# Latent heads: maxima reduced bank by bank, and the next head's keys and first maxima one slot earlier

## The edit

In the latent heads each maxima step gets two reductions, one for each bank, into a small tile of its own (`two`); the second matmul's bank is waited for apart from the first's; after the fourth step one small operation takes the smaller of the two negated values for all four, and the row waits for that. The first unit's maxima go from slots -7 to -4 to slots -8 to -5, the key projections and their high and low parts from slots -9 and -8 to -10 and -9, and the stage starts one slot earlier, at -8. The rows and the second unit's maxima keep their slots. The other attention that uses the same class keeps one reduction.

```diff
+            def maxima_apart(self, dve, due):
+                a, v, p = self.a, self.v, self.p
+                for n, t in due:
+                    if n and t == 0:
+                        v.wait(dve, f"mm{n - 1}")
+                    for b, step in enumerate(("ma", "mx")):
+                        p.wait(dve, f"{step}{n}.{t}")
+                        v.did(nc.vector.tensor_reduce(self.two[:, t, b:b + 1], ps[:, self.MAX + b, :], AX, ALU.max, negate=True), f"{step}{n}.{t}")
+                    if t == 3:
+                        v.wait(dve, f"mx{n}.3")
+                        v.did(nc.vector.tensor_tensor(self.nm[:, n, :], self.two[:, :, 0], self.two[:, :, 1], ALU.min), f"mm{n}")
+
+            def bank_free(self, pe, what, b):
+                k = [use[1] for use in self.max_uses].index(what)
+                line, _, step = self.max_uses[k - 1] if k else (None, None, None)
+                if line == "v":
+                    self.v.wait(pe, ("ma", "mx")[b] + step[2:])
+                elif b == 0:
+                    self.max_free(pe, what)
...
-                        if m == 0:
+                        if m == 0 and not self.BANKS_APART:
                             self.max_free(pe, f"mx{n}.{t}")
...
+                            if self.BANKS_APART:
+                                self.bank_free(pe, f"mx{n}.{t}", col // HALF)
+                                if col:
+                                    p.did(ins, f"ma{n}.{t}")
                             ins = nc.tensor.matmul(ps[:, bank, at:at + w], q, k, start=True, stop=True)
...
                     for n in self.rows_at(s):
                         self.max_free(pe, f"r{n}")
+                        if self.BANKS_APART:
+                            v.wait(pe, f"mm{n}")
...
-            MX_AT, ROW_AT = ((-7, -6, -5, -4), (0, 1, 2, 3)), (-3, 4)
+            BANKS_APART = True
+            MX_AT, ROW_AT = ((-8, -7, -6, -5), (0, 1, 2, 3)), (-3, 4)
...
-                super().__init__("mla", 2, units, -7, MLA_SCALE, first, prep)
+                super().__init__("mla", 2, units, -8, MLA_SCALE, first, prep)
...
+                for h in self.at(-10, s):
+                    self.keys_high(act, h, 0)
                 for h in self.at(-9, s):
-                    self.keys_high(act, h, 0)
-                for h in self.at(-8, s):
                     self.keys_high(act, h, 1)
...
+                for h in self.at(-10, s):
+                    self.keys_low(dve, h, 0)
                 for h in self.at(-9, s):
-                    self.keys_low(dve, h, 0)
-                for h in self.at(-8, s):
                     self.keys_low(dve, h, 1)
...
-                for h in self.at(-9, s):
+                for h in self.at(-10, s):
                     v.wait(pe, f"ql1.{h}")
                     p.did(self.project(h, "k0"), f"k0.{h}")
-                for h in self.at(-8, s):
+                for h in self.at(-9, s):
                     v.wait(pe, f"kl0.{h}")
                     p.did(self.project(h, "k1"), f"k1.{h}")
```

More of the change, by code:

```diff
@@ L911, in build_two_blocks @@
             HEADS, PROJ, MAX, OUT, LEAD, RING = 8, 2, 4, 6, 1, 2
+            BANKS_APART = False
             def __init__(self, name, branch, units, start, scale, first, prep):
@@ L936, in __init__ @@
                     for n, t in self.maxima_at(s):
-                        steps_p.append(f"mx{n}.{t}")
-                        steps_v.append(f"mx{n}.{t}")
+                        steps = [f"ma{n}.{t}"] * self.BANKS_APART + [f"mx{n}.{t}"]
+                        steps_p += steps
+                        steps_v += steps + [f"mm{n}"] * (self.BANKS_APART and t == 3)
                         self.max_uses.append(("v", f"mx{n}.{t}", f"mx{n}.{t}"))
@@ L977, in alloc @@
                 self.Vl = sb(n + "_vl", [P, NT, self.HEADS, 64], F32R, scope)
+                if self.BANKS_APART:
+                    self.two = sb(n + "_two", [P, 4, 2], F32, scope)
                 self.nm = sb(n + "_nm", [P, self.N, 4], F32R, scope)
@@ L1038, in dve @@
                     due = self.maxima_at(s)
+                    if due and self.BANKS_APART:
+                        self.maxima_apart(dve, due)
+                        due = []
                     if due:
@@ L2103, in prep @@
                     at = lambda d, *steps: [f"{step}.{h}" for h in self.at(d, s) for step in steps]
-                    return (flat(at(-17, "qn0", "qp0"), at(-12, "qn1"), at(-10, "qp1"), at(-9, "kh0"), at(-8, "kh1")),
+                    return (flat(at(-17, "qn0", "qp0"), at(-12, "qn1"), at(-10, "qp1"), at(-10, "kh0"), at(-9, "kh1")),
                             flat(at(-19, "ta0", "tb0"), at(-18, "x0"), at(-17, "ql0"), at(-16, "qm0"),
-                                 at(-12, "ta1", "tb1"), at(-11, "x1", "ql1"), at(-10, "qm1"), at(-9, "kl0"), at(-8, "kl1")),
-                            flat(at(-20, "q0"), at(-15, "q1"), at(-9, "k0"), at(-8, "k1")))
+                                 at(-12, "ta1", "tb1"), at(-11, "x1", "ql1"), at(-10, "qm1"), at(-10, "kl0"), at(-9, "kl1")),
+                            flat(at(-20, "q0"), at(-15, "q1"), at(-10, "k0"), at(-9, "k1")))
                 four = lambda step: [f"{step}.{b}" for b in range(4)]
```

## What the kernel has to compute

```python
def mla_attention(c_q, c_kv, k_rope, positions, q_norm_g, kv_norm_g, w_uq, w_ukv):
    q = (rmsnorm_2(c_q, q_norm_g) @ w_uq).reshape(B, S, MLA_HEADS, MLA_QK_DIM)
    q = jnp.concatenate([q[..., :MLA_NOPE_DIM], rope(q[..., MLA_NOPE_DIM:], positions)], axis=-1)
    ...
    k = jnp.concatenate([k_nope, jnp.broadcast_to(k_pe, (B, S, MLA_HEADS, MLA_ROPE_DIM))], axis=-1)
    ...
        s = jnp.einsum('bqhd,bkhd->bhqk', q_blk, k).astype(jnp.float32)
        p = jax.nn.softmax(s, axis=-1).astype(v.dtype)
        return jnp.einsum('bhqk,bkhd->bqhd', p, v)
```

## The kernel as it stood

| | |
|---|---|
| time, median of 3 | 3119.72 us (3118.37 to 3121.61) |
| profiled execution, its own time | 3124.64 us |
| its span | 3122.9 us |
| granted TensorE clock, mean | 0.988 |
| TensorE (PE) busy | 3003.2 us, 96% |
| VectorE (DVE) busy | 1279.3 us, 41% |
| ScalarE (ACT) busy | 938.9 us, 30% |
| GpSimd (POOL) busy | 1142.2 us, 37% |
| chain that ended last | PE 78%, DVE 11%, ACT 4% |

### Its profile

How to read it: one execution, slowest core, us unless ns; L and a number is a source line. 1 busy time by engine, 2 the same in 40 slices (tenths; PEclk the granted TensorE clock), 3 DMA queues, 4 the chain that set the end, 5 groups by cost and what they waited for, 6 DMA issues and landing times.

```text
span 3122.9 us, 39113 instructions
## 1 busy us (share of the span) xinstructions
PE 3003.2 (96%) x14522; PEld 2398.3 (77%) x14522; DVE 1279.3 (41%) x1649; ACT 938.9 (30%) x1546; POOL 1142.2 (37%) x893
## 2 busy tenths in 40 slices
PE   7999998999999999999999999999999999999998
PEld 6778776788777888887887766668788888878876
DVE  2573656311331000002435578860466565661133
ACT  3232555300121000001123356651444444430011
POOL 2424110344445444444445710004434343444445
PEclk9999999999999999999999999999999999999999
DMA  3111000211322111112113310012422323241122
GB/s 129 38 55 45 21 28 14 95 47 47 108 68 84 47 47 47 47 47 101 47 47 114 91 34 14 15 38 71 121 62 78 78 75 84 64 162 47 47 104 88
DMA packets 102914, 202.91 MB, mean 65 GB/s; under 512 B 14608, under 2 KB 27664, under 8 KB 102288
## 3 DMA queue, kind: packets, MB, share of 16 engines
q1 hardware_dynamic: 65808, 123.53, 13.8%
q10 hardware_dynamic: 36992, 77.77, 7.5%
HBM read 157.22 MB, written 31.46 MB: 60 GB/s over the span
## 4 chain that ended last, share of the span: by engine, by line
PE 78%; DVE 11%; ACT 4%; issue 2%; POOL 2%; DMA 1%; ACTq 0%; POOLq 0%; SPq 0%; DVEq 0%
PE ps L348 32%; PE ps L364 13%; PE ps L309 11%; PE ps L1869 7%; PE ps L1072 3%; PE ps L1103 1%; PE ps L2073 1%; DMA raw<-in_stream_dram 1%; DVE mla_ptl L1036 1%; ACT ps L1012 1%; POOL wl L3070 1%; DVE mla_nm L1045 1%; PE ps L1088 1%; PE ps L1732 1%; POOL wh L3068 1%
## 5 line engine op out<-in xcount | busy, mean ns | idle before, releaser
L3068 POOL TENSOR_TENSOR wh<-raw,zeros 128x512 fp32r<-128x512 f32 x440 | 487.2, 1107 | 1938.8 <-PE ps L348 616.1
L3070 POOL TENSOR_TENSOR wl<-raw,wh 128x512 fp32r<-128x512 f32 x440 | 641.7, 1459 | 34.5
L348 PE MATMUL ps<-hth,wh 128*128 128x512 f32 x1168 | 462.2, 396 | 0.4 <-issue 0.3
L348 PE MATMUL ps<-hth,wl 128*128 128x512 f32 x1168 | 461.8, 395 | 0.0
L348 PE MATMUL ps<-htl,wh 128*128 128x512 f32 x1168 | 461.8, 395 | 0.0
L364 PE MATMUL ps<-hth,wh 128*128 128x512 f32 x704 | 286.9, 408 | 2.1 <-DVE fox_vl L1285 2.1
L364 PE MATMUL ps<-hth,wl 128*128 128x512 f32 x704 | 281.0, 399 | 0.0
L364 PE MATMUL ps<-htl,wh 128*128 128x512 f32 x704 | 280.8, 399 | 0.0
L348 PEld LDWEIGHTS ps<-hth,wh 128*128 128x128 f32 x1168 | 219.3, 188 | 55.3 <-DVE dil_ot L2763 0.7
L348 PEld LDWEIGHTS ps<-htl,wh 128*128 128x128 f32 x1168 | 219.2, 188 | 53.6
L348 PEld LDWEIGHTS ps<-hth,wl 128*128 128x128 f32 x1168 | 219.2, 188 | 53.5
(11 more groups left out here) (429 smaller groups left out, 5634.3 us busy)
## 6 DMA issues: line engine op xcount, KB each, us to landing
raw<-in_stream_dram SPq DMA_DIRECT2D x440, 256.0 KB, 2.7
dil_stg<-dil_stg ACTq DMA_DIRECT2D x96, 128.0 KB, 2.4
dil_sz<-vd_dram ACTq DMA_DIRECT2D x12, 512.0 KB, 4.2
heads_raw<-heads_dram ACTq DMA_DIRECT2D x8, 512.0 KB, 7.4
norm_x<-in_x_dram ACTq DMA_DIRECT2D x1, 4096.0 KB, 16.0
x_dram<-norm_x ACTq DMA_DIRECT2D x8, 512.0 KB, 3.2
down_x<-x_dram ACTq DMA_DIRECT2D x1, 4096.0 KB, 12.9
x_dram<-down_x ACTq DMA_DIRECT2D x8, 512.0 KB, 3.1
```

What stands on the lines that cost most here:

```text
L348: ins = nc.tensor.matmul(ps[:, bank + half, :], w[:, j % 2, c:c + P], a[:, k, HALF * half:HALF * half + HALF], start=first and q == 0, sto ...
L3068: nc.gpsimd.tensor_tensor(wh[:, s, :], raw[:, s, :], zeros[:].to_broadcast([P, HALF]), ALU.add).then_inc(w_hi, 1)
L3070: nc.gpsimd.tensor_tensor(wl[:, s, :], raw[:, s, :], wh[:, s, :], ALU.subtract).then_inc(w_split, 1)
```

## Timing with the edit

New time over old: 1.0023, so close to no change.

The kernel takes 3126.63 us (median of 18 runs, 3122.99 to 3128.91) beside 3119.41 us for the kernel before on the same chips (18 runs, 3115.26 to 3122.51): a ratio of 1.0023, 95% interval 1.0017 to 1.0029. It is slower by 7.2 us, the interval being 5.3 to 9.0 us.

A forecast was written before the change was run, and what follows sets the result against it. TensorE's waits were taken to bound the latent heads' stage: banks save 2 us, odd rows lose 2, even rows return 1, keys and maxima lose 10 (1.4 a head, seven heads). About 9 us slower: 3128 us, between 3114 and 3137.

The forecast's parts named there:

- The first keys, 1.4 us a head: First keys' projection, one slot earlier: TensorE reaches it at about 1901.6 and stands 1.4 us until VectorE has read the queries.
- The second keys wait 0.3 us less: Second keys' projection, after the first keys' stall: its wait for the first keys' low part shrinks by perhaps 0.3 us.
- The maxima lose the slot with the query projection, 0.3 us a head: First unit's maxima, moved earlier: they lose the slot whose query projection gave VectorE time, costing another 0.3 us.
- Bank by bank saves 2 us in all: Maxima's matmuls in the latent heads: with two reductions, each stalled slot saves about 0.08 us, 2 us in all.
- the 17 waits that the prediction names: TensorE's waits before the maxima's matmuls for VectorE's reduction: 17 times, 8.1 us over the stage in the kernel before.
- The odd rows lose 2 us in all: Rows without a free slot wait longer by 0.15 us and the small combination, together about 0.3 us: 2 us lost.
- The way to the other side, a stall at the keys that is repaid: Keys' stall lets VectorE catch up; 11.5 us of maxima and row waits mostly vanish: near 3112 us; faster: chance 0.17.
- The free slot for the even row gives back 1 us: Even rows, with a free slot after the first unit's earlier maxima: 1 us given back.

## Afterwards

### Why the prediction was right

The prediction was 3128 us, slower, by about 9 us; measured were 3126.6 us, 7.2 us slower, with 9.1 us added in the stage of the latent heads. The main cause of the loss is the move of the next head's first keys (the projection of the first half of its keys, k0) by one slot: TensorE reaches it while VectorE has not yet read the queries out of the one PSUM bank that both use. It stands there for 1.41 us a head where it lost 0.08 us. The second keys (k1) give back 0.33 us of that, so the keys make 1.00 us of the 1.37 us by which a head became longer. Three runs bear it out. With the slots moved and the maxima left undivided, the kernel took 1.0037 times the time before (interval 1.0024 to 1.0049); with the maxima divided and the slots left, 0.9996 times (0.9986 to 1.0006); and with the change complete but the queries read one slot earlier, 1.0004 times (0.9994 to 1.0013), the first keys' loss then being 0.33 us.

A loss is here what passes from one matmul's start to the next beyond 0.2325 us, the spacing of two matmuls of 512 columns that wait for nothing; it is an average over five of the heads. The even row is that of a head's first unit of queries, the odd row that of its second.

- **The first keys, 1.4 us a head: right.** It came from one place in the timeline: VectorE ended its read of the queries at 1902.97 us and TensorE began the keys at 1903.03 us, so one slot of 1.42 us earlier it would have to stand. Measured: 1.41 us. The kernel before had no slack there to give.
- **The second keys wait 0.3 us less: right.** The loss fell from 0.49 to 0.16 us a head.
- **The maxima lose the slot with the query projection, 0.3 us a head: somewhat too small.** With the slots moved alone, the losses at the maxima rose from 2.12 to 2.57 us a head, by 0.45 us.
- **Bank by bank saves 2 us in all: too small.** With the banks divided alone the losses at the maxima fell by 0.56 us a head, 4.5 us in eight heads. The working was 0.08 us for a stalled step, the 0.23 us of a matmul less 0.15 us for the second reduction; over the 17 waits that the prediction names this makes 1.4 us, not 2. The 0.15 us were too much: each half took 0.68 us, as estimated, but the second begins before the first has ended, and the pair took 1.28 us where one reduction took 1.22 us, so 0.06 us more. The Trainium skill ("Vector Engine (DVE) Microarchitecture Reference", section 5.2, "Measured stream behaviour on trn2") puts the fixed cost of one more VectorE instruction at about 75 ns once it overlaps its neighbours; this trace roughly agrees, with 0.06 us. With 0.06 us the same 17 waits give 2.9 us; where the rest comes from was not traced.
- **The odd rows lose 2 us in all: too small, by about as much.** The loss before that row rose from 0.50 to 1.09 us a head, 4.7 us in eight heads. In one head the timelines of TensorE and VectorE show how, before and then after:

```profile
1897.27 1.22 DVE L1045 TENSOR_REDUCE mla_nm<-ps 128x1 fp32r<-128x1024 f32 x1
...
1897.69 0.39 PE L1090 MATMUL ps<-mla_ptl,mla_vh 128*65 128x512 f32 x1
...
1898.53 0.40 PE L1110 MATMUL ps<-identr,mla_nm 128*1 128x128 f32 x4 [0.46 <-DVE mla_nm L1045]
```

```profile
1894.56 1.28 DVE L1010 TENSOR_REDUCE mla_two<-ps 128x1 f32<-128x512 f32 x2
1894.76 0.39 PE L1119 MATMUL ps<-mla_ptl,mla_vh 128*65 128x512 f32 x1
...
1895.87 0.16 DVE L1013 TENSOR_TENSOR mla_nm<-mla_two 128x4 fp32r<-128x4 f32 x1
...
1896.18 0.40 PE L1145 MATMUL ps<-identr,mla_nm 128*1 128x128 f32 x4 [1.03 <-DVE mla_nm L1013]
```

  After, the last reduction ends at 1895.84 us and the row starts at 1896.18 us, 0.34 us later, with the small operation in between that joins the two halves; before, the row followed its reduction after 0.04 us. That is 0.30 us, and the pair is 0.06 us longer: 0.36 us of added work, near the 0.3 us that the prediction had counted. What it left out is the other 0.22 us: TensorE was ready for the row 0.43 us after the last reduction began, where it had been ready 0.65 us after it. That much of what it saved at the maxima it waits for here. So the gain of the divided banks and their cost at the rows were both about twice what was forecast, and they cancelled as forecast. Only the 0.22 us link the two; that both were mis-sized by as much is for the rest luck.
- **The way to the other side, a stall at the keys that is repaid: it did not come.** Taking 1.08 us a head away from that stall shortened the head's period by 0.77 us, and 0.31 us went to the second keys. Reading the queries earlier in the kernel before, where the keys hardly wait, did not change its time (1.0000, 0.9991 to 1.0010).
- **The free slot for the even row gives back 1 us: right.** The loss was 0.09 us a head before, and is none now; there was little to win. With the banks divided and no free slot it is 0.25 us, which is what the free slot is worth beside the divided banks.

### What to carry to other kernels

A step that is moved ahead in a software pipeline is to be held against the time at which its buffer comes free, read from the timeline to a tenth of a microsecond: where the step now begins just as the buffer is released, moving it earlier gains nothing at that step and stalls the engine in front of it. The reader of that buffer has to be moved first; here that won back most of the loss, and made the changed kernel no faster than the one before. And a wait that is divided in two pays only as far as nothing after it waits for the same last piece, or for work that the division added: with the banks divided alone, the maxima gained 0.56 us a head, the rows lost 0.74 us, and the head's period stayed (36.75 us beside 36.71).

### What the runs showed of the hardware

The small operation that joins the two halves' maxima (L1013, 128 x 4 values) took 0.16 us in 9 of 16 units of the kernel after, and 0.66 to 0.92 us in six of the others, all of them in first units of a head, whose maxima now end where GpSimd splits the next weights (0.24 us in the one left). The timeline of VectorE at one of them, and of GpSimd:

```profile
1914.87 0.91 DVE L1013 TENSOR_TENSOR mla_nm<-mla_two 128x4 fp32r<-128x4 f32 x1
```

```profile
1914.73 1.04 POOL L3104 TENSOR_TENSOR wh<-raw,zeros 128x512 fp32r<-128x512 f32 x1 [36.02 <-PE ps L2359]
```

VectorE's operation ends at 1915.78 us and GpSimd's at 1915.77 us: the small one stood until the large one was done. With the banks divided and the old slots, it took 0.16 to 0.17 us in all 16 units. The Trainium skill has a rule for this ("SBUF — State Buffer", section "SBUF: two separate sides"): VectorE with two SBUF inputs and GpSimd take turns at one shared pair of ports, for a whole instruction. This trace agrees, by 0.91 us against 0.16 us. TensorE lost nothing at the row that waits for this operation (0.00 us a head), as that row comes a slot later.
